# Experts in order of their token counts, with tokens passed through memory, and a rearranged trunk, in a two-layer transformer step

## The edit

Nearly every stage is rewritten.

- Experts: positions of tokens are computed once, and the rows of `h` go to an array in memory by an indirect DMA, one region per place in an order: expert 0 first, then the others by falling count. Every pass loads its 128 rows, turns them with eight transposes and stores its output rows in their place. The second pass also carries up to 32 additional tokens (`EXTRA`), as quarters of the columns on 32 partitions each, with unsplit weights. Passes for what exceeds this run under a condition after the eighth. At the end both rows of every token are gathered, weighted and added to x.
- `x` lies by token (`x_tok`), its squares are summed with `accum_out`, and the scaled x is transposed. The output product has 512 weight columns moving.
- Attention takes two heads a step; the four pooling chunks of the input projection, adaLN products and quarter splits of the output weights stand between steps. Queries are normalised by a factor in the exponential.
- The first eight adaLN products of layer 1 come after the output of layer 0. Order of loads and opening change accordingly.

```diff
+WIDE, EXTRA = 1, P // 4
+CAP = N + EXTRA
+MORE = 5
+PASSES = NE + MORE
...
+            def up(G):
+                p, g = divmod(G, GROUPS)
+                tile = slice(p % 2 * P, p % 2 * P + P)
+                for k in range(KD):
...
+                    last = three(bank[G % 2][:, :], a_hi[:, k, tile], a_lo[:, k, tile], wh, wl, k == 0, k == KD - 1)
...
+            def up_extra(g):
...
+                for k in range(KD):
+                    w = slot(("moe", G, k // 4)).rearrange("p (k n) -> p k n", k=KD // 2)[:, k % 4, :]
+                    for i, rows_ in enumerate(quarters):
+                        last = mm(bank[3][rows_, 0:P], x_x[:, k, :], w[:, i * P:(i + 1) * P],
+                                  start=(k == 0), stop=(k == KD - 1))
+                last.then_inc(s_xup, 1)
...
+            def passes(groups):
+                for G in groups:
+                    p, g = divmod(G, GROUPS)
+                    up(G)
+                    if p == WIDE:
+                        up_extra(g)
+                    if G > groups[0]:
+                        down(G - 1)
+                        if (G - 1) // GROUPS == WIDE:
+                            down_extra((G - 1) % GROUPS)
+                    pe.wait_ge(s_mul, G + 1)
+                    for f in range(2):
+                        last = tr(bank[2][:, f * P:(f + 1) * P], g_tok[:, f * P:(f + 1) * P], ident)
...
+            def attention(l):
...
+                for s in range(NS + 2):
+                    if s < NS:
+                        scores(l, s)
+                    if s <= NS:
+                        ada_beside(l, ADA_STEPS + s)
+                    if s >= 2:
+                        values(l, s - 2)
+                    if s < NG:
...
+                        chunk(l, NQK + 1 + s, bank[POOL_BANK])
+                    if 1 <= s <= NS:
+                        turn_probs(l, s - 1)
...
+            for t in range(NT):
+                for c_ in range(2):
+                    pool.indirect_dma_start(xs, bass.IndirectOffsetOnAxis(ap=dest[:, c_, t:t + 1], axis=0),
+                                            h_nat[:, t, :], None).then_inc(s_xs, 16)
...
+            pool.wait_ge(s_end, 1)
+            for t in range(NT):
+                for c_ in range(2):
+                    pool.indirect_dma_start(y_in[c_][:, t, :], None, xs,
+                                            bass.IndirectOffsetOnAxis(ap=dest[:, c_, t:t + 1], axis=0)
+                                            ).then_inc(s_yin[t], 16)
```

More of the change, by code:

```diff
@@ L47, with ff_order, load_order @@
 GROUPS = NF // 2
[L48 to L53, removed]
+X_WITH = 3
+WIDE, EXTRA = 1, P // 4
+CAP = N + EXTRA
+MORE = 5
+PASSES = NE + MORE
+def ff_order(first, n):
+    out = [(first, 0), (first, 1)]
+    for g in range(first, first + n):
+        if g + 1 < first + n:
+            out += [(g + 1, 0), (g + 1, 1)]
+        out.append((g, 2))
+    return out
+def load_order():
+    out = []
+    out += [("ada", 0, u) for u in range(ADA_FIRST)]
+    for l in range(DEPTH):
+        late = [("ada", l, u) for u in range(ADA_FIRST, ADA_UNITS)]
+        mix = [("mix", l, u) for u in range(MIX_UNITS)]
+        out += mix[:3]
+        for i in range(3):
+            out += [late[i], mix[3 + i]]
+        out += late[3:5] + mix[6:7] + late[5:9] + mix[7:8] + late[9:12] + mix[8:9] + late[12:] + mix[9:]
+        if l == 0:
+            ff = [("ff", g, k) for g, k in ff_order(0, GROUPS)]
+            first = [("ada", 1, u) for u in range(ADA_FIRST)]
+            out += ff[:2] + first[:5] + [("ff", 0, 2)] + first[5:] + [u for u in ff[2:] if u != ("ff", 0, 2)]
+    out += [("moe", g, k) for g, k in ff_order(0, NE * GROUPS)]
+    for p in range(NE, PASSES):
+        out += [("moe", g, k) for g, k in ff_order(p * GROUPS, GROUPS)]
+    return out
@@ new lines, in split_order, with n_loads @@
+def split_order():
+    out = [("mix", 0, u) for u in range(MIX_UNITS)]
+    out += [("ff", g, k) for g in range(GROUPS) for k in range(3)]
+    out += [("mix", 1, u) for u in range(MIX_UNITS)]
+    return out + [("moe", g, k) for g in range(PASSES * GROUPS) for k in range(3)]
+def n_loads(u):
+    return 2 if u[0] in ("ff", "moe") and u[2] < 2 else 1
+RING = load_order()
+RING_AT = {u: i for i, u in enumerate(RING)}
+SPLIT_AT = {u: i for i, u in enumerate(split_order())}
+LANDED = {u: sum(n_loads(RING[j]) for j in range(i % SLOTS, i + 1, SLOTS)) for i, u in enumerate(RING)}
@@ L241, in loads @@
[L241 to L260, removed]
@@ L284, in hi_of, with slot, block, full @@
[L284 to L288, removed]
+        def slot(u):
+            return ring[:, RING_AT[u] % SLOTS, :]
+        def block(u):
+            return slot(u).rearrange("p (k n) -> p k n", k=KD)
+        def full(u):
+            return slot_full[RING_AT[u] % SLOTS]
+        def wait_unit(eng, u):
+            eng.wait_ge(full(u), 16 * LANDED[u])
+        def split_count(sems, u):
+            return sems[SPLIT_AT[u] % SPLIT], SPLIT_AT[u] // SPLIT + 1
@@ new lines, in build, with turned, x_count, turn_bank @@
+        N_ROW_LOADS, N_CACHE_LOADS = 10, 3 * DEPTH
+        def turned(p, i):
+            return 2 * (p - 1) + i + 1 + (p > WIDE)
+        X_TURNED = turned(WIDE, 1) + 1
+        def x_count(n, t, h):
+            return 6 * (n - 1) + X_ORDER[n].index((t, h)) + 1
+        def turn_bank(n, k):
+            return bank[X_BANKS[n][k % len(X_BANKS[n])]]
+        def loaded(p):
+            return 16 * ((p + 1) // 2 + (p > WIDE and (p - WIDE) % 2))
+        def token_bank(p):
+            return bank[4 if p == WIDE + 1 else 3]
@@ L366, in build, with one_pass, more_passes, rest @@
+        def one_pass(p):
+            return range(p * GROUPS, (p + 1) * GROUPS)
+        def more_passes(eng, body):
+            n = eng.value_load(info[:, 0:1], min_val=0, max_val=MORE)
+            def rest(p):
+                with eng.If(n > p - NE):
+                    body(p)
+                    if p + 1 < PASSES:
+                        rest(p + 1)
+                    eng.nop()
+                with eng.Else():
+                    eng.nop()
+            rest(NE)
         blockctx = ctx.enter_context(nc.Block())
@@ new lines, in _, with more @@
+            sp.wait_ge(s_info, 1)
+            def more(p):
+                m = p - NE
+                row = sp.value_load(info[:, 1 + m:2 + m], min_val=0, max_val=(NE - 1) * CAP + 2 * P + EXTRA)
+                e = sp.value_load(info[:, 1 + MORE + m:2 + MORE + m], min_val=0, max_val=NE - 1)
+                tokens(p, xs[ds(row, P), :])
+                w1, w3, w2 = of_expert(e)
+                for u in RING[RING_AT[("moe", p * GROUPS, 0)]:RING_AT[("moe", p * GROUPS, 0)] + 3 * GROUPS]:
+                    expert_unit(u, w1, w3, w2)
+                sp.wait_ge(s_ya, p + 1)
+                sp.wait_ge(s_yv, p + 1)
+                sp.dma_start(xs[ds(row, P), :], y_tok[:, p % 2, :]).then_inc(s_ys[p % 2], 16)
+                sp.wait_ge(s_ys[p % 2], 16 * (p // 2 + 1))
@@ new lines, in _ @@
+            more_passes(sp, more)
+            for i in range(2):
+                sp.wait_ge(s_ys[i], 16 * (NE // 2))
+            sp.wait_ge(s_xys, 64)
+            sp.sem_inc(s_end, 1)
+            sp.wait_ge(s_comb, 1)
+            sp.dma_start(y_prompt[0], x_tok[:, 0, :]).then_inc(s_out, 16)
+            for t in range(1, NT):
+                sp.wait_ge(s_comb, t + 1)
+                sp.dma_start(y_sample[0, (t - 1) * P:t * P, :], x_tok[:, t, :]).then_inc(s_out, 16)
+            sp.wait_ge(s_out, 16 * NT)
@@ new lines, in values @@
+            def values(l, s):
+                t, j = STEPS[s]
+                g = 2 * j // (N_HEADS // N_KV)
+                pe.wait_ge(s_ptk, l * NS + s + 1)
+                if s >= 1:
+                    pe.wait_ge(s_av, l * NS + s)
+                vs = [v_new[:, 0, :]] if t == 0 else [v_new[:, 1, :], v_new[:, 2, :], vc[:, l, :]]
+                for kt, v in enumerate(vs):
+                    for i in range(2):
+                        last = mm(bank[PV_BANK][i * HD:(i + 1) * HD, 0:P], v[:, g * HD:(g + 1) * HD],
+                                  probsT[:, i, kt * P:(kt + 1) * P], start=(kt == 0), stop=(kt == len(vs) - 1))
+                last.then_inc(s_pv, 1)
@@ new lines, in pool_product, with turn_gates @@
+            def pool_product(l, g):
+                if g == 0:
+                    pe.wait_ge(s_pw, 16)
+                pe.wait_ge(s_d, l * NG + g + 1)
+                if g >= 2:
+                    pe.wait_ge(s_pooled, l * NG + g - 1)
+                mm(bank[g % 2][:, 0:N], pw[:, l * NG + g, :], diff[:, g, :], start=True, stop=True).then_inc(s_pool_mm, 1)
+            def turn_gates(l):
+                pe.wait_ge(s_mod[l], 2)
+                for i in range(2):
+                    m = (2 + 3 * i) * KD
+                    last = tr(bank[2][0:2 * KD, i * P:(i + 1) * P],
+                              mod[:, l, m:m + KD, :].rearrange("p d q -> p (d q)"), ident)
```

(173 more changed lines are left out.)

1748 lines of the change are left out of this document (968 added, 780 removed).

## The computation

```python
def _trunk(x, cond, ...):
    s_cond = jax.nn.silu(cond)
    for l in range(DEPTH):                                   # 2
        mod = (s_cond @ ada_w[l] + ada_b[l])[:, None, :]     # (1024, 6144)
        sh1, sc1, g1, sh2, sc2, g2 = jnp.split(mod, 6, axis=-1)
        h = _rms_norm(x, norm1_w[l]) * (1 + sc1) + sh1
        mix_out, k, v = _mixer(h, w_in[l], w_o[l], ...)      # 8 heads of 64, 2 KV heads; 4 pooling windows
        x = x + g1 * mix_out
        h = _rms_norm(x, norm2_w[l]) * (1 + sc2) + sh2
        f = _swiglu(h, w1, w3, w2) if l % 2 == 0 else _moe(h, ...)
        x = x + g2 * f

def _swiglu(h, w1, w3, w2):                                  # 1024 -> 2816 -> 1024
    return (jax.nn.silu(h @ w1) * (h @ w3)) @ w2

def _moe(h, router_w, router_b, w1, w3, w2):
    logits = t @ router_w + router_b
    top_v, top_i = lax.top_k(logits, 2)
    gate = jnp.sum(jax.nn.one_hot(top_i, 8) * jax.nn.softmax(top_v)[..., None], axis=1)
    for e in range(8):
        out = out + gate[:, e:e + 1] * _swiglu(t, w1[e], w3[e], w2[e])
```

## Baseline

| | us |
|---|---|
| median of three runs | 1939.79 (1905.0 to 1944.55) |
| the profiled execution | 1910.91 |
| its span | 1909.1 |
| TensorE busy | 1699.1 (89%) |
| VectorE busy | 1088.4 (57%) |
| ScalarE busy | 886.9 (46%) |

### Profiler output for the unedited kernel

One profiled execution on the slowest core, in us unless ns is written; L12 is line 12 of the kernel. 1 busy time (PEld: TensorE's weight loads), 2 busy tenths in 40 slices (PEclk: granted clock), 3 DMA queues, 4 the chain that ended last, 5 costly groups with the idle time before them and its releaser, 6 DMA issues.

```text
span 1909.1 us, 22827 instructions
## 1 busy us (share of the span) xinstructions
PE 1699.1 (89%) x8251; PEld 1358.3 (71%) x8252; DVE 1088.4 (57%) x1246; ACT 886.9 (46%) x1058; POOL 71.4 (4%) x71
## 2 busy tenths in 40 slices
PE   5779959999996979869989799898998979989997
PEld 3666757888874947767767677676786767868885
DVE  0573342333334733237869678695886958845543
ACT  1633342333325334237647476574764747624441
POOL 0060000000000330000000000000000000000000
PEclk6886989999998959969999999998999989999999
DMA  9446403333326363408969789696896969935540
GB/s 321 130 140 207 142 24 109 132 133 133 132 89 188 111 203 109 133 23 304 357 216 357 246 286 363 217 361 231 303 356 219 355 224 312 349 121 175 180 144 36
DMA packets 318804, 389.96 MB, mean 204 GB/s; under 512 B 20234, under 2 KB 292258, under 8 KB 318498
## 3 DMA queue, kind: packets, MB, share of 16 engines
q1 hardware_dynamic: 313392, 383.29, 60.0%
q10 hardware_dynamic: 5234, 4.44, 0.7%
HBM read 385.86 MB, written 1.84 MB: 203 GB/s over the span
## 4 chain that ended last, share of the span: by engine, by line
PE 81%; DVE 7%; issue 5%; ACT 4%; ACTq 1%; DMA 1%; DVEq 0%
PE bank L675 18%; PE bank L474 15%; PE bank L476 14%; PE bank L475 14%; PE bank L508 3%; PE bank L756 3%; DVE w_lo L1203 3%; PE bank L779 3%; PE bank L637 2%; PE bank L515 2%; PE bank L698 2%; ACT arena L911 1%; PE bank L523 1%; PE bank L606 1%; PE bank L624 1%
## 5 line engine op out<-in xcount | busy, mean ns | idle before, releaser
L1203 DVE TENSOR_TENSOR w_lo<-ring,w_hi 128x2048 fp32r<-128x2048 f32 x317 | 726.8, 2298 | 319.0 <-ACT w_hi L882 319.0
L882 ACT ACTIVATE w_hi<-ring 128x2048 fp32r<-128x2048 f32 x317 | 605.3, 1914 | 270.4 <-PE bank L476 183.1
L474 PE MATMUL bank<-w_hi,a_hi 128*128 128x512 f32 x1056 | 435.1, 412 | 69.1 <-issue 48.1
L476 PE MATMUL bank<-w_hi,a_lo 128*128 128x512 f32 x1056 | 422.6, 400 | 0.2 <-issue 0.2
L475 PE MATMUL bank<-w_lo,a_hi 128*128 128x512 f32 x1056 | 422.0, 400 | 0.0
L474 PEld LDWEIGHTS bank<-w_hi,a_hi 128*128 128x128 f32 x1056 | 205.0, 194 | 114.2 <-issue 73.4
L476 PEld LDWEIGHTS bank<-w_hi,a_lo 128*128 128x128 f32 x1056 | 204.3, 193 | 46.9 <-issue 1.7
L475 PEld LDWEIGHTS bank<-w_lo,a_hi 128*128 128x128 f32 x1056 | 205.3, 194 | 40.0
L1005 ACT ACTIVATE arena<-bank 128x256 f32<-128x256 f32 x132 | 50.7, 384 | 270.9 <-PE bank L476 270.8
L675 PE MATMUL bank<-w_hi,g_hi 128*128 128x512 f32 x528 | 164.4, 393 | 3.8 <-issue 2.8
L675 PE MATMUL bank<-w_hi,g_lo 128*128 128x512 f32 x528 | 163.6, 391 | 0.0
(11 more groups left out here) (157 smaller groups left out, 1448.0 us busy)
## 6 DMA issues: line engine op xcount, KB each, us to landing
ring<-in_moe_w SPq DMA_DIRECT2D x352, 512.0 KB, 5.8
ring<-in_moe_w SPq DMA_DIRECT2D x88, 1024.0 KB, 7.7
ring<-in_ada_w SPq DMA_DIRECT2D x48, 1024.0 KB, 5.3
ring<-in_ffn_w SPq DMA_DIRECT2D x44, 512.0 KB, 4.9
ring<-in_ffn_w SPq DMA_DIRECT2D x11, 1024.0 KB, 7.5
ring<-in_w_in SPq DMA_DIRECT2D x8, 1024.0 KB, 9.7
ring<-in_w_o SPq DMA_DIRECT2D x8, 1024.0 KB, 5.6
ring<-in_w_in SPq DMA_DIRECT2D x8, 256.0 KB, 6.8
```

The source lines that it names most:

```text
L474: mm(out, a_hi_, b_hi_, start=first, stop=False)
L476: return mm(out, a_lo_, b_hi_, start=False, stop=last)
L882: A(hi_of(i), slot(i), ACT.Copy).then_inc(s_hi[split_no(i) % SPLIT], 1)
L1203: V.tensor_tensor(lo_of(i), slot(i), hi_of(i).bitcast(f32), ALU.subtract).then_inc(s_lo[split_no(i) % SPLIT], 1)
```

## Measured

New time over old: 0.8187, so faster.

The changed kernel takes 1563.37 us (median of ten runs, 1561.11 to 1565.27), the kernel before 1917.23 us over its ten (1899.86 to 1950.45): ratio 0.8187, 95% interval 0.8165 to 0.8209.

What follows compares the result with a forecast made beforehand. The prediction took loads to bound the expert stage and added by stage: 725 us ahead of the experts, 812 experts, 30 tail, 1567 us. With timed runs above the profiled one it forecast 1580 us, range 1530 to 1660.

Steps and rivals of the forecast that it cites:

- The expert stage was summed from loads: Expert stage: 290 MB of weights and token rows at 364 GB/s, 797 us, with two corrections 812 us, against 1031.
- a full ring: Start of the expert stage: weights already loaded into the ring take 16 us off the time for loads.
- the loads also bound the undisturbed stretches before: Expert stage of the kernel before: the undisturbed stretch is bound by loads, DMA engines always busy at 366 GB/s.
- the gather (5.36 us) and scatter (5.40 us) matmuls made the boundary, and all of it goes: Between experts, about 116 us apart: TensorE gathers, turns gates, scatters, restarts late at a lower clock; all this goes.
- About 3 us a group for 32 additional tokens, instead of a ninth tile: Expert pass with 160 tokens: 32 additional tokens cost about 3 us in each of 11 groups, 31 us; eight passes remain.
- The stages ahead, 856 to 725 us: Everything ahead of the experts: moved adaLN products, shorter norms and routing, and two-head attention steps leave 725 of 856 us.
- Projections and attention: Both layers, ahead of the experts: two-head steps with four projection chunks inside them save about 28 us a layer.
- The opening: Start of the kernel: the shorter opening norm saves 15 us.
- The start of layer 1: After the first output: second adaLN products move under the norm's wait, taking about 40 of the 54 us at 566 to 620.
- Tail 22 to 30 us: End of the kernel: 22 us becomes 30 us, as rows go to memory and come back by index.
- Plus 13 us because timed runs lay above the profiled one: Whole kernel: timed runs lie above the profiled one, so the sum of 1567 us becomes 1580 us.
- The way to the other side: Whole kernel: two more passes of about 100 us, 130 us back, loads slowed 60 us: about 1970 us; slower chance 0.01.

## Looking back

### Why the prediction was right, and where it missed

The forecast was 1580 us in a range of 1530 to 1660; measured 1563.4 us, ratio 0.8187 (0.8165 to 0.8209). The main cause is in the expert stage: from the first group to the last it shrank by 206 us of 348, because eight passes run back to back at the rate of their loads where nine tiles ran with gaps between the experts. Of the 206 us, 163 came in the seven experts of one tile and 43 in the largest. 149 us came from the stages ahead, and the end gave 7.5 us back.

With the bounds that the forecast used (first product of the experts, end of their last), the stages ahead took 712 us where 725 were forecast, the experts 822 where 812 were, and the tail 27 where 30 were. That their sum, 1561 us, lies so close to the forecast's 1567 is partly luck, because the misses had opposite signs.

- **The expert stage was summed from loads: 290 MB at 364 GB/s, less a full ring, plus the additional tokens, 812 us.** Right in kind, 10 us short: the stage took 822 us from 712 to 1535 us. Eight ordinary passes of 97 us are 776 us, where the loads less the full ring had been put at 781; the additional tokens took 35 us for 31; some 11 us lie at the stage's start and end, which had no term. The loads run at 368 to 369 GB/s with their engines full. With a third of the first product's matmuls left out the ordinary passes stayed at 97 us, and with a third of the bytes left out they fell to 93.5 us, TensorE's own time. The Trainium skill, "DMA: Bandwidth & Descriptors", Specifications, gives about 358 GB/s as a core's limit from HBM and 368 as the vendor's derated figure. The trace's 368 agrees with the second and is above the first.
- **That the loads also bound the undisturbed stretches before.** Wrong by a little: there a group took 8.43 us, TensorE's own time, for it was busy all 34 us of the stretch. The loads ran at 366 GB/s, at which a group's 3.15 MB would take 8.6 us (an estimate), so the stretch lived in part on what the ring had filled in the gaps between experts. Without gaps the loads became the longer by 3.5 us a pass. As the sum went by the loads, this did not harm it.
- **That the gather (5.36 us) and scatter (5.40 us) matmuls made the boundary, and all of it goes.** It went, 119 us an expert to 97, but the reason was half wrong. Cutting the gather to a third and the scatter to a few columns, alone, in the kernel before gave a ratio of 0.9952 (0.9878 to 1.0026). Unrolling the experts there and taking the branches out brought them from 119.2 to 109.9 us each: 65 us of the 163 us that the one-tile experts gained. Cutting the matmuls down as well gave 109.6 us. The rest, 109.6 to 97, is a boundary in which the matmuls and the copies, splits and additions of ScalarE and VectorE lie side by side; with the matmuls cut, the others fill it as long as before. No run takes those out alone. The part about a late restart at a lower clock was right, and it is the one part that shortened the boundary when it was taken out alone: 4.3 to 9.6 us without work, then matmuls 0.43 us apart instead of 0.23, which is the lower of the clock's two levels (1.2 and 2.4 GHz; the mean granted clock from 1096 to 1105 us, with both levels in it, was 0.76). The Trainium skill, "Runtime: NRT & Kernel Launch", Instruction fetch mechanics, says that a taken branch to a place outside the window of instructions at hand must first fetch them, and that kernels therefore prefer full unrolling. The gap is gone in the unrolled kernel, which agrees, but no run separates the fetch from the rest of a branch.
- **About 3 us a group for 32 additional tokens, instead of a ninth tile.** Slightly low: a group rose from 8.43 to 12.07 us, the pass from 97 to 132 us, 35 us instead of 31. The matmuls themselves took 3.03 us; a small transpose of 0.27 us is in the rest. TensorE sets this pass: it was busy for all 105 us of a window in it, the pass kept its length with a third of the weight bytes left out, and it fell to 117 us with a third of the first product's matmuls left out. With 32 of the 40 additional matmuls a group left out it fell to 120.5 us only, because a wait of 0.76 us a group for VectorE then appeared. With a ninth pass in their place the kernel took 1643.97 us, 80.6 more; in the kernel before, the second tile left out was worth 99 us (76 to 122).
- **The stages ahead, 856 to 725 us.** A little short: the first SiLU came at 717.6 us instead of 866.6. No run takes these edits apart, and the mean granted clock rose with them, from 0.87 to 0.95, so the sizes below are those of whole stages and not of single edits. Projections and attention, with two heads a step and the pooling chunks between the steps, became 26 and 30 us shorter (28 each forecast; the clock rose from 0.84 to 0.93 and 0.96 there), norm and routing 19 us (20). The opening gave 29 us (15 forecast): squares summed in ScalarE's pass and x scaled by token leave 5 us from the last adaLN product to the first projection, where it was 24. The start of layer 1 gave 31 us (40 forecast). The adaLN products put behind the output of layer 0 did not lengthen that stage, 56.5 us with them and 57.8 without, but they are not free. From the last addition to x to the next stage's first product it is 18.9 us with them (209.3 to 228.2), most of it TensorE with these products, and 8.0 us at the start of layer 1 without them (511.9 to 520.0), so they cost some 11 us (an estimate from these two).
- **Tail 22 to 30 us.** Right, 27 us from the end of the last product: the last rows are stored, a gather by index on the chain lands after 5.36 us, then come nine VectorE steps of 1.2 us.
- **Plus 13 us because timed runs lay above the profiled one.** This term missed. It was read from the kernel before, whose runs spread by 50 us with the clock ahead of the experts. The kernel after spreads by 4 us, and its median is 0.1 us from its profiled run. Without this term the forecast was 1567 us.
- **The way to the other side, an expert with more than 160 tokens, an attention that gains nothing and row transfers that slow the loads.** None happened: eight passes with 88 groups, 26 and 30 us gained in the attention stages, and loads at 368 GB/s.

### What to carry to other kernels

Before crediting a boundary to the matmuls seen in it, look at what the other engines do in the same microseconds, and take out one engine's share alone: here TensorE's gather and scatter alone gave nothing, and the branches alone 65 of 163 us. Sum an expert stage by its bytes and by its matmuls and keep both sums; at 97 and 93.5 us a pass they were so close that removing gaps moved the limit from one to the other. A branch or loop jump between blocks of dense matmuls is to be priced with the slow restart behind it, about 9 us an expert here. Before crediting a stage's gain to its edits, compare the granted clock before and after: here it rose from 0.87 to 0.95 ahead of the experts.

### What was not expected of the hardware

- The gap at a loop's jump back was 9.1 to 9.6 us of TensorE time without work, at a branch alone 4.3 to 6.8 us, and matmuls came at the lower clock for 3.4 us after the first branch and 5.4 us after the first jump. The chain calls it issue.
- The time of the kernel before goes with its trunk's clock: in its profile the clock granted from 100 to 200 us was 0.76 and the first expert group came at 866.6 us; in the profile of the kernel before with its experts unrolled, with the same trunk, the clock there was 0.63 and the group came at 895.1 us. In five profiles with this trunk that group came at 850.2 to 900.4 us, with a mean clock ahead of it of 0.89 in the first case and 0.84 in the last. In five profiles of the rearranged trunk that group came at 714.6 to 718.0 us.

```profile
100.00:200.00 100.00, 87.54 (x447) 60.27 (x450) 41.50 (x91) 29.69 (x80) 30.03 (x29) 0.63 0.50 159
```

```profile
100.00:200.00 100.00, 87.53 (x530) 62.42 (x531) 48.24 (x104) 35.33 (x92) 30.79 (x30) 0.76 0.55 174
```

The first is the unrolled kernel, the second the kernel before: TensorE is busy for the same 87.5 us of both and gets through 447 and 530 matmuls. What decides between them no run here settles.
- 32 narrow float32 matmuls with 32 columns held and 128 moving, four at a time on the quarters of the array's columns, took 1.96 us together, 61 ns each; eight with 256 moving columns took 1.07 us. They overlap: the trace's single records of them are 274 ns long on average, as long as that of a transpose of 128 by 128 (272 ns), so only the time of the whole group gives their price.
